# Norm and state-space scan of a two-model kernel merged into one block: the start state of each core's chunks as weighted sums, a scan over 17 columns, rotation tables kept in SBUF

## The chip, the cores and the metric

The kernel runs as one program on the 8 cores of one Trainium2 chip. The cores do not exchange data: each computes everything up to the scan for the whole sequence, and from there on only its own 128 of the 1024 positions (and 2 before them). The metric is the device time of the slowest core in microseconds (us).

## The reference, cut to what matters

A first block (mLSTM, differential attention, memory attention) gives x. The second block begins with a norm and a diagonal complex state-space model of 64 groups with 64 states and 16 channels each:

```python
h = modulate(rms_norm(x, norm1_g), sh1, sc1)                    # (1024, 1024)
u = h.reshape(bsz, seqlen, 64, 16)
mag = exp(lr * dt); abr, abi = mag * cos(li * dt), mag * sin(li * dt)
bu_re, bu_im = einsum('blgh,gph->blgp', u, bbar_re), einsum(..., bbar_im)
_, _, xr, xi = associative_scan(_ssm_combine, (a_r, a_i, bu_re, bu_im), axis=1)
y = einsum('ghp,blgp->blgh', c_re, xr) - einsum('ghp,blgp->blgh', c_im, xi)
y = gelu(y.reshape(bsz, seqlen, 1024) + d * h)
val, gate = split(y @ w_out, 2); mix = val * sigmoid(gate)      # then FFN, conv block, FFN
```

## The kernel before, in words

Channels lie on the 128 partitions, positions along the free dimension; `x1` holds x as 8 tiles of 128 x 1024. All state is fp32. Time is cut into 128 chunks of `STEP` = 8 positions; a core owns 16 chunks (`OWN_C`) and works on 17 columns (`WC`), the last chunk before its own included. Groups go in pairs (2 x 64 states on 128 partitions), 8 pairs to a pass, 4 passes.

**Projection** (`project_out`, L1008). 16 weight tiles, each with two halves of 18 matmuls of 128 x 512 in fp32r (L1182). ScalarE rounds a weight tile to its high part (`split`, L1099), VectorE subtracts for the low part (L1141), VectorE adds each half into `x1` (L1161). Between the halves each engine takes one round of a side program, `ScanPrep` (L676): `next(side)` once a half. Rounds 0 to 5 are small parameters; then `EACH` = 5 rounds a pass follow, overlapped by three (`parts`, L853): round k = 0, 1 the phases of 145 columns (L802 to L811), k = 2, 3 the two factors `ab`, k = 4 `bbar_apart`, k = 5, 6 TensorE transposes them (L994), k = 7 TensorE makes the kernels (L1002). ScalarE turns the phases into sine and cosine (L873 to L879) and stores them to DRAM (L866). There are 29 rounds for 32 halves. GpSimd makes `ca` (L946); for each pass after the first it waits for TensorE's kernels of the pass before, and only after all four passes does it sum the squares that ScalarE makes at tiles 9 to 15 (L1088, L1114). ScalarE's square m waits for the sum of m - 2, ahead of the next `split` in its order.

**Norms** (`norms`, L1226), a block of its own with a barrier of all engines behind it. TensorE sums the squares over the partitions; ScalarE takes Ln and Exp to get `both`, the two norms' joint factor (L1266, L1268). VectorE multiplies each of 8 tiles by it (L1322), ScalarE adds the shift (L1274), SyncE stores the tile to DRAM (L1356). A core cuts out its own 130 columns as a sum of 8 products with a 0/1 mask `pick` (L1311 on VectorE, L1345 and L1348 on GpSimd), because the program is the same on all cores. At its end SyncE issues the loads of pass 0.

**Scan** (`scan`, L1365). For each pass SyncE loads `scan_u` (8 transfers, L1207), `scan_g` (L1211), the tables (L1215) and the core's own 17 columns of them (L1216, rows of 68 bytes), `scan_ca` (L1219) and the Toeplitz kernels (8 transfers, L1222), with two buffers each, and after the last pass the first 8 tiles of the tail's weights. TensorE makes `scan_v` for all 128 chunks (L1434). VectorE turns it by the tables (L1498 to L1506), scans 1024 columns twice (L1509), picks the own columns with 8 masked sums (L1523), turns back (L1533, L1541). GpSimd picks the own input (L1577, L1580). TensorE then makes `scan_y`, 3 matmuls a group (L1453, L1455), ScalarE copies each of 4 banks (L1482), TensorE transposes (L1465), VectorE adds d * h (L1552), ScalarE applies gelu (L1487). TensorE's order is inputs(r), outputs(r - 1).

**Tail** (`second_tail`, L2297). Matmuls of 128 x 130 fp32 against a ring of 8 weight tiles (L2445).

## Time and profile before

| | us |
|---|---|
| median of 2 runs (1660.89 to 1685.54) | 1673.22 |
| the profiled execution | 1608.73 |
| its span, slowest core (core 1) | 1606.9 |
| busy in it: TensorE | 1301.9 (81%) |
| VectorE | 814.1 (51%) |
| ScalarE | 503.6 (31%) |
| GpSimd | 188.1 (12%) |

The spans of the 8 cores lie between 1595.2 and 1606.9 us, their mean granted clocks between 0.908 and 0.912. The profile comes from one execution, the times from others: the two runs are 52 and 77 us longer than it. Busy shares are averages over stages that are bound by different things, so the table says little about one stage; positions in time are counted from the start of the span.

### The profile page before, as it was taken

The numbers are of one execution on the slowest core, as the hardware profiler recorded it, in microseconds if no ns is written. First come the engines' busy times: TensorE is split into PE (matmuls) and PEld (weight loads), VectorE is DVE, ScalarE is ACT, GpSimd is POOL, SyncE is SP. The second block draws the span as 40 slices with busy tenths as digits, with TensorE's granted clock in tenths as the row PEclk, the third lists the DMA queues.
The fourth block names the chain that finished last, engine by engine and source line by source line (L and its number), as shares of the span: only waits on it lengthen the run. The fifth ranks groups of instructions, "written<-read, shape, count | busy, mean of one in ns | idle before, by whom it ended". The sixth has DMA issues, their size and how long they took to land. (4 is left out here: it accounts for less than half of the span.)

```text
span 1606.9 us, 19649 instructions; the slowest of 8 cores (1595.2 to 1606.9 us)
## 1 busy us (share of the span) xinstructions
PE 1301.9 (81%) x7782; PEld 1098.9 (68%) x7782; DVE 814.1 (51%) x1456; ACT 503.6 (31%) x957; POOL 188.1 (12%) x138
## 2 busy tenths in 40 slices
PE   3689979899968999999857677670376999999998
PEld 2577755777756777767635466550366999999998
DVE  2756845344424766766637898646695110032001
ACT  4522323555522444445541233225011210011010
POOL 0200000000010000000002244452732000000000
PEclk8799989999979999999978888895687999999999
DMA  6255530222217333323255333316998578877885
GB/s 186 80 175 179 170 135 14 80 66 66 92 58 242 102 111 107 128 81 112 82 162 205 136 134 128 123 56 170 203 189 223 195 249 289 286 246 249 299 285 172
DMA packets 105655, 251.66 MB, mean 157 GB/s; under 512 B 18518, under 2 KB 51926, under 8 KB 102872
## 3 DMA queue, kind: packets, MB, share of 16 engines
q1 hardware_dynamic: 99196, 221.23, 45.4%
q10 hardware_dynamic: 3456, 16.04, 2.8%
q0 software_dynamic: 2912, 13.14, 2.2%
q8 instruction: 62, 1.02, 0.3%
q14 instruction: 29, 0.24, 0.0%
HBM read 222.30 MB, written 28.07 MB: 156 GB/s over the span
## 5 line engine op out<-in xcount | busy, mean ns | idle before, releaser
L2445 PE MATMUL tail_acc<-tail_h,tail_ring 128*128 128x130 f32 (+1 forms) x1792 | 206.2, 279 | 7.1 <-ACT tail_h L2410 7.1
L2445 PEld LDWEIGHTS tail_acc<-tail_h,tail_ring 128*128 128x128 f32 x1792 | 205.7, 194 | 7.6 <-issue 7.6
L200 PE MATMUL diff_half<-hH,wH 128*128 128x512 f32 x256 | 109.0, 426 | 26.8 <-ACT diff_q L2036 9.2
L1182 PE MATMUL out_half<-out_mixH,out_wH 128*128 128x512 f32 x192 | 85.2, 444 | 37.5 <-DVE out_wL L1141 22.3
L200 PE MATMUL diff_half<-hH,wL 128*128 128x512 f32 x256 | 104.5, 408 | 0.0
L200 PE MATMUL diff_half<-hL,wH 128*128 128x512 f32 x256 | 104.3, 407 | 0.0
L2445 PE MATMUL tail_acc<-tail_g,tail_ring 128*128 128x128 f32 (+1 forms) x832 | 96.4, 275 | 0.0
L2445 PEld LDWEIGHTS tail_acc<-tail_g,tail_ring 128*128 128x128 f32 x832 | 94.7, 191 | 0.0
L138 DVE TENSOR_TENSOR wL<-w_stage,wH 128x1024 fp32r<-128x1024 f32 x44 | 55.7, 1272 | 71.2 <-ACT wH L133 62.3
L200 PE MATMUL mlstm_half<-hH,wH 128*128 128x512 f32 x192 | 80.2, 418 | 12.5 <-DVE wL L138 11.0
L2091 ACT ACTIVATE diff_p<-diff_scores,diff_max 128x128 f32<-128x128 f32 (+7 forms) x64 | 47.0, 741 | 128.5 <-DVE diff_max L2148 128.5
L2526 DVE TENSOR_TENSOR tail_g<-tail_acc,tail_gate 128x130 f32<-128x130 f32 (+1 forms) x44 | 12.9, 293 | 145.5 <-PE tail_acc L2445 145.5
L1182 PE MATMUL out_half<-out_mixL,out_wH 128*128 128x512 f32 x192 | 81.6, 425 | 0.0
L1182 PE MATMUL out_half<-out_mixH,out_wL 128*128 128x512 f32 x192 | 81.1, 423 | 0.0
L200 PEld LDWEIGHTS diff_half<-hH,wH 128*128 128x128 f32 x256 | 51.1, 200 | 41.8 <-issue 23.9
L200 PE MATMUL mlstm_half<-hL,wH 128*128 128x512 f32 x192 | 77.3, 403 | 0.0
L200 PE MATMUL mlstm_half<-hH,wL 128*128 128x512 f32 x192 | 77.2, 402 | 0.0
L314 DVE SCALAR_TENSOR_TENSOR diff_w_ada<-diff_w_ada,diff_c_rows 128x1024 f32<-128x1024 f32 x60 | 72.5, 1218 | 8.4 <-DMA diff_w_ada<-in_w_ada 8.3
L1182 PEld LDWEIGHTS out_half<-out_mixH,out_wH 128*128 128x128 f32 x192 | 40.0, 208 | 52.4 <-DVE out_wL L1141 24.0
L2205 PE MATMUL diff_scores<-diff_k,diff_q 128*128 128x512 f32 (+3 forms) x192 | 68.1, 491 | 4.2 <-ACT diff_p L2091 2.1
L802 POOL TENSOR_TENSOR prep_tca<-prep_pwr,prep_bc 128x1152 f32<-128x1152 f32 x8 | 19.3, 2410 | 397.8 <-DVEq L781 397.4
L1434 PE MATMUL scan_v<-scan_u,scan_g 128*64 128x128 f32 x256 | 23.0, 364 | 45.9 <-PEq L1249 20.8
(383 smaller groups left out, 2718.3 us busy)
## 6 DMA issues: line engine op xcount, KB each, us to landing
tail_ring<-in_w_ffn_in SPq DMA_DIRECT2D x88, 512.0 KB, 4.9
diff_w_ada<-in_w_ada SPq DMA_DIRECT2D x60, 512.0 KB, 4.1
w_stage<-in_w_in SPq DMA_DIRECT2D x36, 512.0 KB, 5.2
y_mlstm<-in_w_ada SPq DMA_DIRECT2D x36, 512.0 KB, 6.1
tail_ring<-in_w_ffn_out SPq DMA_DIRECT2D x32, 512.0 KB, 5.3
tail_ring<-in_conv_w_in SPq DMA_DIRECT2D x24, 512.0 KB, 5.1
tail_ring<-in_ssm_w_out SPq DMA_DIRECT2D x16, 512.0 KB, 8.4
prepared_tables<-prep_tables ACTq DMA_DIRECT2D x4, 1740.0 KB, 6.6
```

The costliest lines, as they stand in the source:

```text
L138: dve.tensor_tensor(self.wL[:, t % 2, :], self.stage[:, t % 2, :], self.wH[:, t % 2, :].bitcast(F32), ALU.subtract).then_inc(self.lo, 1)
L200: last = pe.matmul(bank(n, c0, c1), w[:, b, k * P:(k + 1) * P], s["rhs"](x, k)[:, c0:c1], start=(k == 0 and w is self.wH and x == 0), stop ...
L314: dve.scalar_tensor_tensor(out=wada[:, n % ADA_SLOTS, :], in0=wada[:, n % ADA_SLOTS, :], scalar=1.0, in1=cB[:, :], op0=ALU.mult, op1=ALU.m ...
L802: link(eng.tensor_tensor(o, x, y, op))
L1182: last = pe.matmul(banks[n % HALVES][:, :], w[:, t % 2, k * P:(k + 1) * P], x[:, k, b * BANK:(b + 1) * BANK], start=(k == 0 and x is mixH ...
L1434: last = pe.matmul(accV[i][e * HALF:(e + 1) * HALF, q * P:(q + 1) * P], G[:, b, i, q * P + e * HALF:q * P + (e + 1) * HALF], U[:, b, 2 * q ...
L2091: act.activation(pr[:, i % 2, m, 0:n], sc[m][:, 0:n], ACT.Exp, scale=SCALE, bias=mx[:, m:m + 1], accum_out=rs[:, m:m + 1]).then_inc(A.sem, 1)
L2205: last = pe.matmul(sc[m][:, c0:c1], qz[:, h % 2, m, j * P:n], kh[:, h % 2, c0:c1], start=True, stop=True)
L2445: last = pe.matmul(acc[t % NACC][:, s["c0"]:W], ring[:, n % RING, j * P:(j + 1) * P], s["rhs"][:, k, s["c0"]:W], start=(k == 0), stop=(k = ...
L2526: dve.tensor_tensor(gw[:, i, c0:W], sums(("ffn", n, 1, i))[:, c0:W], gate[:, i % 2, c0:W], ALU.mult).then_inc(ffn_v[n].sem, 1)
```

## The change

The two blocks `norms` and `scan` become one, `ssm`. In it the states are no longer scanned over all 128 chunks. For the 7 x 16 chunks that can lie before a core's own (`SUPERS`, `BACK`), the products of `scan_v` with decayed rotation tables are summed over 16 chunks (`inner`), and these 7 sums, weighted by a second table that is zero for what lies behind the core, give the state at the start (`outer`). A separate matmul makes the 16 own columns (`own` on TensorE), and the scan runs over 17 columns a pair. The tables have 41 columns a pair, are made in two halves in the side program of the projection and stay in SBUF. The own 130 columns of x and of `both` come from matmuls with a diagonal mask. `scan_y` takes 2 matmuls a group. `ca` is loaded by 4 transfers a pass that ScalarE issues. The modulation gains move to the projection's start. The order inside a pass and between the passes changes with the program texts below.

```diff
@@ side program of the projection
-    BEGIN, EACH = 6, 5
-    ROUNDS = BEGIN + EACH * PASSES + 3
+    BEGIN, TABLES, EACH = 6, 4, 3
+    ROUNDS = BEGIN + TABLES + EACH * (PASSES - 1) + 5
@@ ScalarE
-                    act.dma_start(self.env["tab_d"][r], self.tab[:, :, :]).then_inc(self.tab_out, 16)
...
+            if part is not None and part[1] == 0:
+                act.wait_ge(*self.RT.after("phase", half))
+                act.activation(sn, x, ACT.Sin).then_inc(self.AT.sem, 1)
+                act.activation(cs, x, ACT.Sin, scale=0.5).then_inc(self.AT.sem, 1)
...
+                act.activation(self.mag[:, :, :], self.mag[:, :, :], ACT.Exp, scale=float(STEP)).then_inc(self.AT.sem, 1)
@@ VectorE, second round of a half
+                    dve.wait_ge(*self.AT.after("mag", half))
...
@@ VectorE, factors of a pass
-                if k in (2, 3):
+                if k in (0, 1):
@@ project_out, VectorE
+                gains(dve)
                 split(0)
@@ ssm, SyncE
+                g(0)
+                toeplitz(0)
+                sp.wait_ge(constants, 1)
+                store(0)
+                store(1)
+                inputs(0)
+                g(1)
+                store(2)
+                store(3)
+                inputs(1)
+                toeplitz(1)
+                store(4)
+                store(5)
+                inputs(2)
+                g(2)
+                store(6)
+                store(7)
+                inputs(3)
+                g(3)
+                toeplitz(2)
+                toeplitz(3)
@@ ssm, TensorE
+                def take(dst, src):
+                    for n, c in enumerate([*range(1, CORES), 0]):
+                        h0 = 0 if c else HALO
+                        last = pe.matmul(dst[:, h0:W], diag[:, c, :], src[:, c * OWN + h0 - HALO:(c + 1) * OWN], start=(n == 0), stop=(n == CORES - 1))
...
+                    pe.wait_ge(*Q.after(f"u{CORES - 1}", r))
+                                last = pe.matmul(accO[e * HALF:(e + 1) * HALF, o:o + OWN_C],
+                                                 G[:, b, i, q * P + e * HALF:q * P + (e + 1) * HALF], u_w[:, b, 2 * q + e, 0:OWN_C], start=True, stop=True)
...
+                            pe.matmul(o, u_w[:, b, g, :], Tz[:, b, g, :], start=True, stop=False)
+                            last = pe.matmul(o, z_w[:, b, g // 2, g % 2, :], ca[:, b, g, :], start=False, stop=True)
...
+                    else:
+                        pe.wait_ge(*VX.after("own_h"))
...
+                inputs(0)
+                pe.wait_ge(*A.after("square"))
...
+                own(0)
+                for r in range(1, PASSES):
+                    inputs(r)
+                    outputs(r - 1)
+                    own(r)
+                outputs(PASSES - 1)
@@ ssm, ScalarE: both, states_out(0), shift 0 and 1, copies of the own x, shift 2 and 3,
@@ states_out(1), squares, rstd_own, shift 4 to 7, own h, then per pass:
+                for r in range(PASSES):
+                    for i in range(NY):
+                        act.wait_ge(*TY.after(f"y{i}", r))
...
+                    if r + 2 < PASSES:
+                        states_out(r + 2)
@@ ssm, VectorE
+                    dve.tensor_tensor(prod[0][:, :, :, 0, :], v[0], back[0], ALU.mult).then_inc(V.sem, 1)
...
+                        dve.reduce_sum(sums[:, i, :, :].rearrange("p q s -> p (q s)"), prod[i].rearrange("p q s u i -> p (q s) (u i)"), AX.X).then_inc(V.sem, 1)
...
+                for k in range(SLOTS):
+                    scaled(k)
...
+                inner(0)
+                scaled(4)
+                scaled(5)
+                outer(0)
+                own(0)
+                back(0)
+                inner(1)
+                scaled(6)
+                scaled(7)
+                own_h()
+                outer(1)
+                own(1)
+                back(1)
+                outputs(0)
+                for r in range(2, PASSES):
+                    inner(r)
+                    outer(r)
                     own(r)
                     back(r)
+                    outputs(r - 1)
+                own_x()
                 outputs(PASSES - 1)
```

## Rows read from the trace of the kernel before

In a timeline a row is start us, duration us, engine, line, operation, tiles, count, and in brackets the idle time before it and what ended it. PE is TensorE, PEld its weight load, DVE VectorE, ACT ScalarE, POOL GpSimd, SPq SyncE's issues.

**Rows 1.** Busy time in windows: end of projection, norms, scan.

```profile
core 1: us, PE busy (x) PEld busy (x) DVE busy (x) ACT busy (x) POOL busy (x), PEclk, DMA share, GB/s
894.00:1071.00 177.00, 136.20 (x624) 109.85 (x624) 125.89 (x116) 53.73 (x53) 63.95 (x26) 0.87 0.33 119
1071.00:1132.00 61.00, 9.18 (x24) 5.62 (x24) 38.96 (x46) 26.88 (x25) 24.43 (x10) 0.58 0.63 155
1132.00:1252.00 120.00, 75.25 (x704) 66.57 (x704) 87.62 (x117) 13.06 (x25) 53.97 (x68) 0.78 0.97 193
```

**Rows 2.** Chain that ended last, its first pieces: start, us, what.

```profile
1252.43 8.81 PE tail_acc L2445 x64
1261.46 3.58 PE tail_acc L2445 x32
```

**Rows 3.** Timeline of SyncE's queue in two passes.

```profile
1160.50 8.59 SPq L1207 DMA_DIRECT2D scan_u<-s_in  x8
...
1170.62 10.23 SPq L1216 DMA_DIRECT2D scan_turn_own<-prepared_tables  x1
...
1189.68 8.54 SPq L1207 DMA_DIRECT2D scan_u<-s_in  x8
```

**Rows 4.** Timeline of the norms and the scan's start.

```profile
1078.87 1.06 ACT L1268 ACTIVATE tail_ring<-tail_ring 128x1024 f32<-128x1024 f32 x1
...
1087.51 2.07 ACT L1274 ACTIVATE tail_ring<-tail_ring,mods 128x1024 f32<-128x1024 f32 x1 [7.58 <-DVE tail_ring L1322]
...
1109.32 3.76 SPq L1207 DMA_DIRECT2D scan_u<-s_in  x8
...
1132.06 5.55 PE L1434 MATMUL scan_v<-scan_u,scan_g 128*64 128x128 f32 x64 [20.82 <-PEq L1249]
```

**Rows 5.** Waits in 870 to 1071: us in total, times, longest us.

```profile
PE prep_transposed L994 <- issue: 20.8, 2, 12.9
...
PE out_half L1182 <- DVE out_wL L1141: 16.6, 3, 7.3
ACT squares L1114 <- POOL square_sums L1088: 14.9, 2, 13.1
```

**Rows 6.** VectorE groups by form, 834 to 1071: busy us, mean ns, idle before.

```profile
L811 DVE SCALAR_TENSOR_TENSOR prep_phase<-prep_phase 128x1160 f32<-128x1160 f32 x8 | 10.9, 1362 | 0.1
...
L802 DVE TENSOR_TENSOR prep_phase<-prep_v,prep_step_no 128x1160 f32<-128x1160 f32 x4 | 7.4, 1847 | 0.0
...
L808 DVE TENSOR_SCALAR prep_phase<-prep_phase 128x1160 f32<-128x1160 f32 x8 | 6.1, 765 | 0.3
```

**Rows 7.** Timelines of the projection, three engines: start us, us, what, idle before.

```profile
911.92 1.23 DVE L802 TENSOR_TENSOR prep_ab<-prep_phase 128x1024 f32<-128x1024 f32 x1
...
984.35 3.31 DVE L802 TENSOR_TENSOR prep_ab<-prep_phase 128x1024 f32<-128x1024 f32 x1
...
1006.43 3.68 PE L1002 MATMUL prep_transposed<-prep_ca,prep_bbar_apart 128*32 128x128 f32 x32
...
1064.68 0.69 DVE L1161 TENSOR_TENSOR x<-out_half,x 128x512 f32<-128x512 f32 x1 [3.51 <-PE out_half L1182]
```

**Rows 8.** DMA issues 1070 to 1256: count, KB each, median us to landing.

```profile
scan_u<-s_in SPq DMA_DIRECT2D x32, 128.0 KB, 7.9
```

**Rows 9.** GpSimd groups by form, 835 to 1256.

```profile
L1580 POOL TENSOR_TENSOR scan_u_own<-scan_u_own,scan_u_part 128x272 f32<-128x272 f32 x28 | 24.6, 878 | 2.2
...
L1577 POOL TENSOR_TENSOR scan_u_part<-scan_u,pick 128x272 f32<-128x272 f32 x28 | 21.1, 753 | 2.2
```

**Rows 10.** VectorE groups by form, 1071 to 1256.

```profile
L1523 DVE SCALAR_TENSOR_TENSOR scan_states_own<-x,pick,scan_states_own 128x272 f32<-128x272 f32 x28 | 17.8, 637 | 1.0
...
L1498 DVE TENSOR_TENSOR x<-scan_v,scan_tables 128x1024 f32<-128x1024 f32 x4 | 4.9, 1223 | 15.2 <-issue 15.1
```

**Rows 11.** VectorE groups, whole span: a reduction.

```profile
L586 DVE TENSOR_REDUCE mem_max<-mem_scores 128x8 f32<-128x2048 f32 x4 | 9.2, 2291 | 8.0 <-PE mem_scores L622 8.0
```

**Rows 12.** Timeline of ScalarE in the scan.

```profile
1191.08 0.59 ACT L1482 ACTIVATE x<-scan_y 17x512 f32<-17x512 f32 x1 [2.03 <-PE scan_y L1455]
```

More of the change, by code:

```diff
@@ L281, in build @@
             ring_landed = [sem(f"tail_w_landed{n}") for n in range(RING)]
[L282 to L285 removed]
+            ssm(nc, a, env, x1, acc, sq, xw, hw, yw, ring, ring_landed)
             second_tail(nc, a, {**env, "halo": pick[:, CORES:CORES + 1], "ring": ring, "ring_landed": ring_landed}, xw, yw, out)
@@ new lines, in _, with inputs @@
+                pe.wait_ge(constants, 1 + CORES)
+                for k in range(KD):
+                    last = take(picked(k), x1[:, k, :])
+                    if k % PICKED == PICKED - 1 or k == KD - 1:
+                        last.then_inc(PN.sem, 1)
+                pe.wait_ge(*A.after("both"))
+                take(both_w, both).then_inc(PN.sem, 1)
+                def inputs(r):
+                    b = r % 2
+                    pe.wait_ge(in_g[b], 16 * (r // 2 + 1))
+                    pe.wait_ge(in_u[b], 16 * STEP * (r // 2 + 1))
+                    if r:
+                        pe.wait_ge(*V.after("ii", r - 1))
+                    else:
+                        pe.wait_ge(*A.after("own2"))
+                    for i in range(2):
+                        for q in range(QPAIRS):
+                            for e in range(2):
+                                last = pe.matmul(accV[i][e * HALF:(e + 1) * HALF, q * P:q * P + USED],
+                                                 G[:, b, i, q * P + e * HALF:q * P + (e + 1) * HALF], U[:, b, 2 * q + e, 0:USED], start=True, stop=True)
+                    last.then_inc(TV.sem, 1)
@@ L1271, in _, with shift @@
+                def shift(k):
+                    act.wait_ge(*VX.after(f"scaled{k}"))
                     if k >= SLOTS:
@@ new lines, in _ @@
+                shift(0)
+                shift(1)
+                for b in range(PICKED):
+                    k0, k1 = b * PICKED, min(KD, (b + 1) * PICKED)
+                    act.wait_ge(*PN.after(f"own{b}"))
+                    act.activation(xw[:, k0:k1, :].rearrange("p k s -> p (k s)"),
+                                   accV[b // 2][:, b % 2 * BANK:b % 2 * BANK + (k1 - k0) * W], ACT.Copy).then_inc(A.sem, 1)
+                shift(2)
+                shift(3)
+                states_out(1)
@@ L1314, in _, with scaled @@
-                step(dve.memset(xw[:, :, :], 0.0))
-                step(dve.memset(both_w[:, :], 0.0))
-                take(lambda c0, c1: xw[:, :, c0:c1], lambda c0, c1: x1[:, :, c0:c1], range(HERE))
-                dve.wait_ge(*A.after("both"))
-                dve.wait_ge(*V.after("gains"))
-                for k in range(KD):
+                def scaled(k):
                     if k >= 2:
@@ L1350, in _ @@
-            @block.sync
-            def _(sp):
-                tables.g(sp, 0)
-                for k in range(KD):
-                    sp.wait_ge(*A.after(f"shift{k}"))
-                    sp.dma_start(env["h_d"][k * P:(k + 1) * P].rearrange("p j c -> p (j c)"), hs[:, k % SLOTS, :]).then_inc(h_out[k % SLOTS], 16)
-                for b in range(SLOTS):
-                    sp.wait_ge(h_out[b], 16 * KD // SLOTS)
-                tables.inputs(sp, 0)
-                tables.turns(sp, 0)
-                tables.outputs(sp, 0)
```

670 lines of the change are left out of this document (336 added, 334 removed).

## The prediction, made before the changed kernel ran

> **What bounds the kernel now.** I read the windows by stage first, then the chain of waits, then timelines inside the stages. The tail is one chain of matmuls on TensorE and starts at 1252.4 [rows 2]. Nothing of it is changed, so all that counts is when it can start. Before it lie two blocks of 61 and 120 us with TensorE busy for 9 and 75 of them [rows 1]. In the scan the DMA engines' share is 0.97 [rows 1]: the reader sees a stage bound by transfers. SyncE's queue shows it pass by pass: the inputs of two passes are issued 1160.5 and 1189.7, 29.2 us apart, and 10.2 us of that SyncE stands at the load of the core's own table columns [rows 3]. VectorE has 87.6 / 4 = 22 us of work a pass [rows 1], three quarters of the period.
>
> In the norms `both` is ready at 1079.9, the first tile's shift runs at 1087.5, because VectorE still cuts out own columns, the first input load is issued at 1109.3 and the first matmul of the scan runs at 1132.1, released by the block barrier, not by data [rows 4].
>
> The projection's last 177 us hold 136 us of TensorE [rows 1]. The gaps are waits for the side program: 20.8 us in two waits at the transposes, 16.6 in three for the low weights; ScalarE stands 14.9 us for GpSimd's sums [rows 5]. There VectorE sets the pace.
>
> **The change, part by part.** The sum is made against the profiled execution, 1608.7 us (1.8 outside its span).
>
> *Projection.* Removed on VectorE: the phases of 4 x 1160 columns, 10.9 + 7.4 + 6.1 = 24.4 us in three groups [rows 6], besides their fill. Added: the same steps on 2 x 656 columns, 24.4 x 1312 / 4640 = 6.9 us, some 5 us of small products, and two waits for ScalarE's five passes, about 4 us each (its 1024 columns take 1.06 [rows 4], and it changes tables); behind each wait stand the adds and the next low weights, and TensorE behind those. So rounds 6 to 9 cost nearly what they did. What remains is the order: the passes follow three halves apart, not five, and end at round 23, not 28. At full rate a half is 3.51 + 0.69 = 4.2 us [rows 7]. But GpSimd's products, which the kernels release, now come when VectorE makes factors and mixes: beside GpSimd one such product takes 3.31 us, alone 1.23 [rows 7]. Going through the rounds one by one I get the factor of pass 1 in round 14 contended, the six mixes half so, passes 2 and 3 contended in part, and the last kernels at half 23 at about 1006.5, where before half 23 also had its kernels, those of the third pass [rows 7]. Then it still had a pass to go and a gap of 12.9 us [rows 5]; now 3.7 us of kernels and nine halves remain: 1006.5 + 3.7 + 9 x 4.2 = 1048, against the last half's end at 1068.9 (its add is one half after the row of 1064.7 [rows 7]). Gain 20; bounds 0 (all saved goes to contention) and 35 (the three groups plus the 12.9 less what is added). GpSimd ends its products at about 999, so its sums come before ScalarE's third square needs one.
>
> The Trainium skill, page "SBUF — State Buffer", section "Who interferes with whom", speaks against this part: a Vector instruction with two SBUF inputs contends with a GpSimd one that reads SBUF, and the later waits. The trace agrees, 3.31 against 1.23 us.
>
> *The start of the merged block* (t = 0 at 1071.0). `both` is ready at 8.9 as before [rows 4]. VectorE no longer cuts out columns (four masked sums before the tiles), the gains are done earlier: costed at nothing, since they lie beside the column sums on TensorE, cover that stays. ScalarE first issues four loads of `ca`: the eight of the inputs, with as many bytes, take 3.8 us free and 8.6 under load [rows 3, 4]; I take 3.5, the DMA engines being lightly loaded. Shifts at 2.07: tile 0 ends at 14.6, tile 1 at 16.7. Stores landed at 21, loads issued till 25, landed 7.9 later [rows 8]: first matmul at 33, not 61. The 72 matmuls with the diagonal mask cost 3.58 / 16 = 0.22 us each, 16 us [rows 2]; they start at 5.4 and hide behind this wait; if the loads came sooner than 22, they would be the bound.
>
> *Chain of the passes.* TensorE's v takes 5.5 [rows 4], till 38.5. `inner` is four products of 896 columns from PSUM, 0.875 x 1.22 = 1.07 each [rows 10], and two reductions of 1792, 0.875 x 2.29 = 2.0 each [rows 11]: 8.3 us. The 22 small operations behind it hold half the columns or less of one at 0.64 [rows 10]; bounds 0.15 and 0.64; I take 0.25, so 5.5 in all, of which own and back are 4.3. The own matmul has no row: it loads the same weights as v for 16 columns, so 2 to 5.5; I take 4.5, nearest to v. It waits for GpSimd, 8 x (0.88 + 0.75) = 13 us from the input's landing [rows 9], so it runs 46.5 to 51 in pass 0, and v(1) to 56.5. `scan_y` goes from three matmuls a group to two: a bank of 2.62 [rows 12] to 1.75, four banks and the transposes 9.5.
> Pass 0 on VectorE: inner to 47, two tiles scaled, own and back to 57. Pass 1: inner to 65.3, two tiles, own h to 71.5, which ScalarE must shift (2.5) before it copies the first bank of pass 0; this new wait holds banks 2 and 3 and the transposes back until 79.5, and behind them own(1). From there the cycle is own 4.5, VectorE 4.3 beside v(r + 1) 5.5, outputs 9.5 = 19.5 us, instead of 29.2. Own(1) ends 84.5, own(2) 104, own(3) 123.5; back(3) 127.8, outputs 137.3, add and gelu 139.8. The tail starts at 139.8 instead of 181.4: gain 41.6.
> Transfers: SyncE waits for shift 5 (53) before the inputs of pass 2 (landed 70, needed 84.5) and for the banks of pass 0 before its Toeplitz kernels (landed 90, needed 109): hidden by that cycle. The weight ring comes at about 118, before 139.8. What is late next is TensorE and VectorE taking turns.
>
> Sum: 20 + 42 = 62; the profiled execution would be 1547. The median shown is 64.5 above the profiled execution of before; I keep the difference: 1673.2 - 62 = **1611**.
>
> **The rivals.** A: the projection gives nothing, as VectorE stays contended throughout and TensorE waits for factors until the last round. For it: DVE busy 126 of 177 us [rows 1] and the tripled products. Against: five rounds fewer at the end. Gain 42, 1631.
>
> B: the block stays bound by transfers. Per pass 4 MB remain of 5.8, all but `g` in rows of 512 bytes, and `ca` is split over partition halves; 29.2 x 4 / 5.8 = 20 us a pass if the mean rate holds, up to 27 if `ca` in short rows costs as much as inputs under load; ScalarE, blocked at its issues, holds the shifts. Then the tail starts at 33 + 4 x 27 + 15 = 156, gain 25, with the projection 45: 1628; with A, 1648.
> The Trainium skill, page "DMA: Bandwidth & Descriptors", section "Rules for kernel authors", says that transfers to two partition halves serialize and that more issuing engines add no bandwidth. No row here shows either; by it B gains weight.
>
> C, slower: `inner` runs at the contended price. GpSimd picks inputs for 13 of each 19.5 us. If its products and reductions took 3.31 / 1.23 = 2.7 times as long, inner is 22.4, 14 more a pass, 56 in all; with A's loss 42 - 56 = -14, so 1687. It decides from inner above 8.3 + 42 / 4 = 18.8 us. Against: products that read PSUM take 1.22 on average in four passes with GpSimd at work beside some [rows 9, 10].
> The same section of the "SBUF" page of the Trainium skill says that a Vector instruction with one SBUF input at most doesn't contend; by it C falls.
>
> D: VectorE and TensorE overlap more (small operations 0.15, own 2 us): 3 us a cycle and a projection gain of 30: 1673.2 - 85 = 1588.
>
> **How the numbers follow.** Forecast 0.62, A 0.15, B 0.14 (with or without A), C 0.04, D 0.05. The cases of 25 to 85 us gain reach from 1588 to 1648. The shown runs spread over 25 us, and the profiled execution lies 64 below them: a median nearer to profiled level is possible, hence the low end at 1540; the high end is 1650. About 2% (33 us) is what a measurement of this kernel can tell from no change. Faster by more: the forecast, D, most of A and half of B, 0.83; within: 0.13; slower: C, 0.04.
>
> **What would show it.** First `v` matmul about 33 us after the norm sums start; inner 8.3; from own(1) on a period of 19.5 with TensorE and VectorE in turn and the DMA share well below 0.97; the last half of the projection at about 1048. Wrong if the period follows the transfers, if own(0) waits for GpSimd later than 51, or if the projection's end doesn't move.

## The result, and the profile after

The changed kernel takes 1556.7 us (median of 12 runs, 1554.2 to 1663.8), the kernel before, in the same comparison, 1633.9 (10 runs, 1605.8 to 1754.5). Some executions of either kernel run several per cent longer, with a lower granted clock on one die; both runs shown beforehand were of that kind, and the ratio leaves such runs out: without them the kernel before lies at 1605.8 to 1610.1. The ratio is **0.970, 95% interval 0.9645 to 0.9754**: faster, by 2.5 to 3.6%. The forecast was 1611, range 1540 to 1650.

To see where the time went, each core's span is cut in four. The projection runs from its first matmul to the first one on the square sums, the block from there to the first matmul of the tail. The means over the 8 cores, in us:

| | starts at | projection | block | of it, to the first `v` | of it, from there | tail |
|---|---|---|---|---|---|---|
| before | 832.0 | 234.9 | 179.5 | 61.2 | 118.3 | 355.1 |
| changed | 831.9 | 219.7 | 144.2 | 35.7 | 108.5 | 353.2 |
| gain | | 15.2 | 35.3 | 25.5 | 9.8 | 1.9 |

The sum is 52.4; the two profiled executions, 1608.7 and 1557.2, differ by 51.5. On a single core the stages scatter: the projection starts between 828.8 and 835.4, and the block of before lasts from 176.2 to 185.3. The prediction had read core 1 alone (projection 237.1, block 181.4).

Most of the block's gain, 25.5 of 35.3, lies ahead of the first `v`. SyncE's queue in the kernel before, on core 1, behind the inputs of pass 0 that [rows 4] shows issued at 1109.32:

```profile
1113.75 7.95 SPq L1216 DMA_DIRECT2D scan_turn_own<-prepared_tables  x1
1121.75 3.37 SPq L1219 DMA_DIRECT2D scan_ca<-prepared_ca  x1
1125.16 6.16 SPq L1222 DMA_DIRECT2D scan_toeplitz<-prepared_kernels  x8
```

There the inputs went out 38.2 us into the block, behind the stores of all 8 tiles, and the first `v` ran 22.7 us later, when SyncE had issued its last load (1131.3) and the barrier opened. In the changed kernel (core 4) they go out at 22.4, behind the stores of two tiles, and `v` follows 13.6 us later without a barrier. These are readings of two timelines; no run puts the barrier or the stores back.

The busy time by windows of the changed kernel, on its slowest core: the end of the projection (177 us, as long as that of [rows 1]), the block until the first `v`, and the rest of the block.

```profile
core 4: us, PE busy (x) PEld busy (x) DVE busy (x) ACT busy (x) POOL busy (x), PEclk, DMA share, GB/s
881.60:1058.80 177.20, 141.40 (x644) 113.65 (x643) 128.09 (x120) 46.43 (x51) 76.93 (x33) 0.88 0.25 85
1058.80:1094.80 36.00, 19.81 (x152) 17.73 (x153) 5.05 (x4) 16.00 (x14) 3.23 (x11) 0.81 1.11 198
1094.80:1202.20 107.40, 68.00 (x848) 59.37 (x849) 76.62 (x148) 25.01 (x41) 47.14 (x67) 0.79 0.96 169
```

The reader is to see two things. The first `v` now comes after 36 us, not 61. And the DMA engines' share is still 0.96 to 1.11, where the prediction said it would be well below the 0.97 of [rows 1]: fewer bytes (169 GB/s for 107.4 us against 193 for 120), and yet the engines are as busy.

In the timeline of TensorE, a pass is `v`, the outputs of the pass before, and the own matmul (here passes 0 to 2; rows of y are left out but for the first behind each wait):

```profile
1094.81 4.83 PE L1410 MATMUL ssm_v<-ssm_u,ssm_g 128*64 128x112 f32 x64 [16.19 <-issue]
...
1107.36 3.60 PE L1426 MATMUL ssm_own<-ssm_u_own,ssm_g 128*64 128x16 f32 x64 [5.73 <-POOL ssm_u_own L1376]
1111.49 5.02 PE L1410 MATMUL ssm_v<-ssm_u,ssm_g 128*64 128x112 f32 x64 [0.52 <-issue]
...
1134.83 0.61 PE L1443 MATMUL ssm_y<-ssm_toeplitz,ssm_u_own 128*17 128x128 f32 x2 [12.03 <-ACT x L1520]
...
1141.84 2.04 PE L1426 MATMUL ssm_own<-ssm_u_own,ssm_g 128*64 128x16 f32 x64
...
1152.62 0.58 PE L1443 MATMUL ssm_y<-ssm_toeplitz,ssm_u_own 128*17 128x128 f32 x2 [5.62 <-DVE ssm_states_own L1611]
...
1162.76 2.04 PE L1426 MATMUL ssm_own<-ssm_u_own,ssm_g 128*64 128x16 f32 x64
```

From one own matmul to the next it is 20.92 us, where the prediction had 19.5. The 12.03 us behind `ACT x` are the forecast hold: ScalarE may copy the first bank of pass 0 only behind its other work. VectorE's timeline in the same pass shows the ring:

```profile
1143.93 0.88 DVE L1579 TENSOR_TENSOR ssm_own_products<-ssm_own,turn_tab 128x128 f32<-128x128 f32 x4 [11.62 <-PE ssm_own L1426]
...
1149.34 3.03 DVE L1611 TENSOR_TENSOR ssm_states_own<-ssm_own_back 64x136 f32<-64x136 f32 x4
...
1157.36 3.93 DVE L1553 TENSOR_REDUCE ssm_super_sums<-x 128x56 f32<-128x1792 f32 x2
...
1164.85 0.88 DVE L1579 TENSOR_TENSOR ssm_own_products<-ssm_own,turn_tab 128x128 f32<-128x128 f32 x4 [2.56 <-PE ssm_own L1426]
```

Own matmul 2.1, own and back on VectorE 8.7 (1143.93 to the outputs' start at 1152.62), outputs 10.1 until the next own matmul: 20.9. `inner` lies beside the outputs, and VectorE still waits 2.56 us behind it. From 1152.6 to 1156.0, behind a wait of 5.62, TensorE's granted clock is 0.50, the lower of its two levels (1.2 GHz; 1.00 is 2.4); there two matmuls of the outputs take 0.43 us from start to start, later 0.22, so that the outputs carry 1.7 us of the lower clock.

### The profile page after: what moved, and what is told of

It reads as the page before. It is cut to its first block and busy times, and to the rows that moved or that the text cites. A ratio compares the mean times of both kernels' runs of the same rounds, so it can differ in the third digit from the quotient of the medians.

```text
span 1555.3 us, 20191 instructions; the slowest of 8 cores (1544.0 to 1555.3 us)
## 1 busy us (share of the span) xinstructions
PE 1304.8 (84%) x8054; PEld 1102.7 (71%) x8054; DVE 759.1 (49%) x1449; ACT 496.1 (32%) x958; POOL 160.8 (10%) x138
## 5 line engine op out<-in xcount | busy, mean ns | idle before, releaser
L2533 PE MATMUL tail_acc<-tail_g,tail_ring 128*128 128x128 f32 (+1 forms) x832 | 96.4, 275 | 0.0
L204 PE MATMUL mlstm_half<-hH,wH 128*128 128x512 f32 x192 | 80.8, 421 | 13.4 <-DVE wL L142 11.9
L2614 DVE TENSOR_TENSOR tail_g<-tail_acc,tail_gate 128x130 f32<-128x130 f32 (+1 forms) x44 | 12.9, 293 | 145.5 <-PE tail_acc L2533 145.5
L1228 PEld LDWEIGHTS out_half<-out_mixH,out_wH 128*128 128x128 f32 x192 | 40.0, 208 | 56.7 <-DVE out_wL L1186 22.9
L204 PEld LDWEIGHTS diff_half<-hH,wL 128*128 128x128 f32 x256 | 51.4, 201 | 12.1
```

Source lines behind the costliest of these rows:

```text
L204: last = pe.matmul(bank(n, c0, c1), w[:, b, k * P:(k + 1) * P], s["rhs"](x, k)[:, c0:c1], start=(k == 0 and w is self.wH and x == 0), stop ...
L1228: last = pe.matmul(banks[n % HALVES][:, :], w[:, t % 2, k * P:(k + 1) * P], x[:, k, b * BANK:(b + 1) * BANK], start=(k == 0 and x is mixH ...
L2533: last = pe.matmul(acc[t % NACC][:, s["c0"]:W], ring[:, n % RING, j * P:(j + 1) * P], s["rhs"][:, k, s["c0"]:W], start=(k == 0), stop=(k = ...
L2614: dve.tensor_tensor(gw[:, i, c0:W], sums(("ffn", n, 1, i))[:, c0:W], gate[:, i % 2, c0:W], ALU.mult).then_inc(ffn_v[n].sem, 1)
```

## The experiments

Each is measured in the stages of the table above, as means over the 8 cores of its profiled execution, beside the changed kernel's 219.7, 144.2 and 1557.2 us. Times inside the block are counted from its start. Each but the last two has one or two executions, which is why the stages are compared and not the totals.

**k1_tables_last**: the table rounds at the end of the side program.

```diff
-        i = n - self.BEGIN
+        i = n - (self.ROUNDS - self.TABLES)
-        first = n - self.BEGIN - self.TABLES
+        first = n - self.BEGIN
```

> The four table rounds of the projection's side program come last (rounds 20 to 23) instead of first (6 to 9); nothing else differs from the changed kernel. The tables are first read in the merged block. Theory P (the projection's shortfall lies in the table rounds: two waits for ScalarE of 7.7 us and about 20 us of VectorE work at a place where TensorE waits for low weights, 8.7 and 5.2 us, and for the first factor, 5.5 us): the projection, 219.7 us on the mean of the cores, falls by 8 to 14, the block stays at 144. Rival C (contention with GpSimd sets the projection, wherever the tables stand): less than 3 us, because the products then collide earlier. Rival: the tables' two waits at the end, where ScalarE's squares and weight splits stand behind them, cost the same there: no change.

Measured: projection 223.3, 3.6 longer; block 144.9. Theory P, by which the table rounds ahead of the passes hold them up, falls. Between the two rivals this run does not decide: on core 4 TensorE still waits 7.9 us for low weights in the table rounds at the end (6.4 and 1.5), and the first transposes wait 12.2 instead of 5.5. Contention itself did not grow: what the 35 VectorE products of 1024 columns take above 1.22 us each comes on core 1 to 18.0 us here, 18.2 in the changed kernel and 24.4 in the kernel before.

**k2_no_pool_products**: GpSimd's products for `ca` only in pass 0.

```diff
+            if not r:
                 tt(tmp[0], pw[0], c[0], ALU.mult)
                 tt(tmp[1], pw[1], c[1], ALU.mult)
...
+            if not r:
                 tt(q4(self.ca[:, 0, :]), tmp[0], tmp[1], ALU.add)
```

> GpSimd makes the C times powers products of pass 0 only; for passes 1 to 3 it stores the same buffer again and only signals, so the output is not the reference's. All other engines do the same work. It measures the contention of VectorE and GpSimd in the projection. Theory P: contention costs the projection of the changed kernel 10 us or more (VectorE's 12 factor products and 4 mixes that now take 2.2 to 3.6 us instead of 1.22 lose about 25 us, of which TensorE has to wait for 10 to 15): 219.7 falls to 205 to 210. Rival (TensorE is not held by these, only by the table rounds before): under 4 us.

Measured: projection 203.4, 16.3 shorter; block 144.5; 1538.0 in all. VectorE's groups by form in the projection (line, engine, tiles, count, busy us, mean ns, idle before), first the changed kernel:

```profile
L1186 DVE TENSOR_TENSOR out_wL<-out_w_stage,out_wH 128x768 fp32r<-128x768 f32 x15 | 20.0, 1335 | 4.3 <-ACT out_wH L1131 4.2
L809 DVE TENSOR_TENSOR prep_ab<-prep_phase 128x1024 f32<-128x1024 f32 x8 | 16.3, 2035 | 0.3
L809 DVE TENSOR_TENSOR prep_phase<-prep_pwi,prep_bbar 128x1024 f32<-128x1024 f32 x8 | 15.8, 1977 | 0.3
...
L1192 DVE TENSOR_TENSOR out_mixL<-out_y,out_mixH 128x1024 fp32r<-128x1024 f32 x4 | 8.7, 2235 | 0.0
```

and without GpSimd's products:

```profile
L1188 DVE TENSOR_TENSOR out_wL<-out_w_stage,out_wH 128x768 fp32r<-128x768 f32 x15 | 16.2, 1078 | 5.3 <-ACT out_wH L1133 5.3
...
L809 DVE TENSOR_TENSOR prep_phase<-prep_pwi,prep_bbar 128x1024 f32<-128x1024 f32 x8 | 9.8, 1225 | 0.3
L809 DVE TENSOR_TENSOR prep_ab<-prep_phase 128x1024 f32<-128x1024 f32 x8 | 9.8, 1224 | 0.3
...
L1194 DVE TENSOR_TENSOR out_mixL<-out_y,out_mixH 128x1024 fp32r<-128x1024 f32 x4 | 4.6, 1220 | 0.4 <-ACT out_mixH L1141 0.4
```

The instructions of 1024 columns take 1.22 us alone and 2.0 to 2.2 in the mean of the changed kernel: 3.8 + 6.5 + 6.0 + 4.1 = 20.4 us in these four groups, and the stage gives back 16.3. The contention of [rows 7], in passes 1 to 3, thus costs the projection 16.3 us; it is more than the whole gain of this stage. No wait of TensorE in this stage names GpSimd on core 4, so it is VectorE through which the products act.

**k3_own_h_early** and **k8_scaled_early**: the own `h` ahead of the first `inner`; then also the scalings and shifts of tiles 4 to 7 (VectorE's side; ScalarE's order follows it).

```diff
+                own_h()            # k3 and k8
+                scaled(4)          # k8, as the next three
+                scaled(5)
+                scaled(6)
+                scaled(7)
                 inner(0)
```

> The own columns of h are scaled on VectorE before the first inner sums, where it idles for 27 us, and shifted on ScalarE right after the squares, instead of after the second inner sums. Theory H (the copies of pass 0's output banks wait for own h, 74 us into the block): outputs(0) no longer waits, the first copy of a bank comes at about 62 instead of 75 us into the block, own(1) follows 10 us earlier, and the block falls from 144 to 134, less 2.5 for own h itself being off the chain. Rival T (the passes wait for transfers, inputs of pass 2 are issued 65 us in and landed at 75 or so): the gain is given back by waits for transfers and the block stays within 3 us of 144.

Measured for k3: block 141.6, 2.6 shorter and not 10; 1560.4 in all. The hold only changed its owner. ScalarE's timeline, then TensorE's, on core 2:

```profile
1133.46 3.86 ACT L1483 ACTIVATE tail_ring<-tail_ring,mods 128x1024 f32<-128x1024 f32 x2 [15.19 <-DVE tail_ring L1534]
1137.12 1.08 ACT L1520 ACTIVATE x<-ssm_y 17x512 f32<-17x512 f32 x2
...
1137.78 0.61 PE L1443 MATMUL ssm_y<-ssm_toeplitz,ssm_u_own 128*17 128x128 f32 x2 [8.05 <-ACT x L1520]
```

The bank copies (L1520) stand behind the shifts of tiles 6 and 7 (L1483), and these wait for VectorE, which scales them only after the `inner` of pass 1.

> The own columns' h is finished before the first inner step, and so are the scalings of tiles 4 to 7 and their shifts, while VectorE and ScalarE wait for the first scan matmul anyway; the logarithm for the own columns comes behind them on ScalarE. Nothing is left out. Theory order (with own h early alone, ScalarE's bank copies of pass 0 still stood behind the shifts of tiles 6 and 7, which waited for the inner step of pass 1: 8.05 us of TensorE's time): TensorE goes through the outputs of pass 0 without the pause, own products of pass 1 start 8 to 11 us earlier, the block goes from 141.6 to 131 to 134 us, and the execution from 1560 to about 1550. Rival, loads: the first own matmul or the inputs of passes 1 and 2 take over as the bound, and the block stays at 138 or more. Rival, contention: the four scalings beside the masked sums and GpSimd cost VectorE so much that the first matmul of the scan moves back from 35.7 us by over 2 us.

Measured for k8: that pause is gone on every core, and the own matmul of pass 1 runs 67.9 us after the block's start on core 0 (70.4 on core 1), not 83 to 84. But the block is 141.1 in the mean (1552.5 in all), from 134.3 on core 0 to 147.2 on core 1: the rival of the loads. TensorE's waits on core 1 (us in total, times, longest):

```profile
PE ssm_v L1410 <- DMA ssm_g<-prepared_g: 16.6, 2, 12.1
PE ssm_y L1443 <- DMA ssm_toeplitz<-prepared_kernels: 7.7, 1, 7.7
```

Neither wait exists in the changed kernel. What the chain gains in pass 1, the transfers of passes 2 and 3 take back.

**k4_loads_later**: the Toeplitz kernels of pass 0 and its `ca` behind the stores and the inputs.

```diff
-                toeplitz(0)
                 sp.wait_ge(constants, 1)
                 store(0)
                 store(1)
                 inputs(0)
+                toeplitz(0)
```

> The Toeplitz kernels of pass 0 are issued after the inputs of pass 0, and ca of pass 0 after shift 3, instead of before the first stores of h. Theory Q (the first stores land 10 us after they are issued because 3 MB of loads in short rows stand before them): the first v matmul comes at 28 to 30 us into the block instead of 36, and the block is 4 to 7 us shorter as long as the later chain is not held by own h. Rival: stores land late for their own writes to DRAM, about as late as before: the first v stays at 35 or more, and the Toeplitz kernels, now later, are not missed.

Measured: the first `v` at 30.9 instead of 35.7, yet the block at 148.8, 4.6 longer; 1562.8 in all. SyncE's queue on core 0, where the block starts at 1056.2:

```profile
1076.44 9.03 SPq L1329 DMA_DIRECT2D ssm_toeplitz<-prepared_kernels  x8
1085.52 1.36 SPq L1321 DMA_DIRECT2D ssm_g<-prepared_g  x1
1086.92 1.15 SPq L1302 DMA_DIRECT2D s_in<-tail_ring  x2
1105.45 3.76 SPq L1313 DMA_DIRECT2D ssm_u<-s_in  x8
```

The first stores, now without those loads ahead of them, let the inputs of pass 0 go 5.5 us after their own issue (11.7 in the changed kernel on core 4): that part of the theory holds. But the stores of tiles 2 and 3 now go out beside the delayed loads, and the inputs of pass 1, which wait for them, are issued 18.5 us after those stores (1086.9 to 1105.4), in the changed kernel 11.9. They come 49.2 us into the block, against 40.7. A gain at one place of the queue was paid at the next.

**k6_reduce_twice**: both reductions of `inner` done a second time.

```diff
+                        dve.reduce_sum(sums2[:, i, :, :]..., prod[i]..., AX.X)
                         dve.reduce_sum(sums[:, i, :, :]..., prod[i]..., AX.X).then_inc(V.sem, 1)
```

> In each pass VectorE does the two long reductions of the inner step once more, into a spare tile that nothing reads: 3.93 us more of VectorE in each of the four passes, 15.7 us in all. Theory chain (after pass 0 the period is a ring own matmul, own and back on VectorE, outputs on TensorE; VectorE idles 2.4 to 2.6 us in it before it may start the own products): of the 3.93 us only 3.93 - 2.5 = 1.4 us shows in passes 2 and 3, nothing in pass 1 (11.6 us idle there), and in pass 0 about 4 us (TensorE's own matmul waits for GpSimd until after the reductions, so part of it is covered too): the block goes from 144.2 to 147 to 151 us and the execution from 1557 to about 1562. Rival, VectorE bound: the whole 15.7 us shows, block 160, execution 1573. Rival, transfers bound the period: nothing shows, block 144.

Measured: block 157.1, 12.9 longer; 1569.0 in all. On core 4 the own products of pass 1 start at 96.4 instead of 85.1: in the first two passes all 3.9 us show, twice, since ScalarE's shifts of tiles 6 and 7 wait for VectorE behind both (the other 3.5 us are a later start by 0.7, steps pushed beside GpSimd, such as 1.64 for 0.59 at the products of `outer`, and an own matmul of 2.8 for 2.0). From then on the period is 22.9 and 21.6 against 20.9 and 20.7, so 2.0 and 0.9 more (expected 1.4). VectorE is thus the bound up to pass 1, and later 2.0 and 0.9 of the 3.9 us show; the theory was near on the ring and wrong on the start, and the measured 12.9 lies nearer to the rival's 15.7 than to its own 3 to 7.

**k10_no_picks**: GpSimd picks no own input for passes 2 and 3; the old columns stay.

```diff
+                    if r >= 2:
+                        pool.wait_ge(*Q.after(f"u{CORES - 1}", r - 1))
+                        pool.memset(u_t[:, :, 0:1], 0.0).then_inc(Q.sem, 2 * CORES)
+                        continue
```

> GpSimd picks the core's own input columns only in passes 0 and 1; for passes 2 and 3 the old ones stay in the tile, so that GpSimd does nothing beside VectorE from about 75 us after the start of the block on. Theory contention: the own and back steps of passes 1 and 2, which take 8.6 us beside GpSimd and 4.4 in pass 3 without it, take 4.4 too; they lie on the ring that sets the period, so the block goes from 144.2 to about 136 and the execution from 1557 to about 1549. Rival, the steps are slow by themselves (short operations one behind the other, 3.0 us for the four small adds): they stay at 8.6 us and the block at 144. In both, the inner step, which reads PSUM, stays at 8.1 us.

Measured: block 139.5 in the mean, from 134.1 to 144.0 by core; 1552.8 in all. VectorE on core 0, pass 1:

```profile
1132.60 0.89 DVE L1583 TENSOR_TENSOR ssm_own_products<-ssm_own,turn_tab 128x128 f32<-128x128 f32 x4 [11.26 <-PE ssm_own L1430]
...
1135.75 1.27 DVE L1615 TENSOR_TENSOR ssm_states_own<-ssm_own_back 64x136 f32<-64x136 f32 x4
1137.05 1.04 DVE L1628 SCALAR_TENSOR_TENSOR s_y_own<-s_h_own,col,ssm_yt 128x128 f32<-128x128 f32 x4
```

and the outputs behind it, on TensorE:

```profile
1137.28 0.38 PE L1447 MATMUL ssm_y<-ssm_toeplitz,ssm_u_own 128*17 128x128 f32 x2 [1.61 <-DVE ssm_states_own L1615]
```

Own and back take 4.5 us (1132.60 to 1137.05); the four small adds of L1615 take 1.27, which took 3.03 in the changed kernel, and the whole step 8.5 there. The period on this core falls to 15.2 (1132.60 to 1147.85 and 1163.09), 5.7 less than 20.9. Of that, 4.0 are these steps. The other 1.7 are TensorE's: it now waits 1.61 us ahead of the outputs, not 5.62, its granted clock is 1.00 from 1137.3 to 1140.7, and two matmuls of the outputs take 0.22 us from the first on. So a wait on the ring is paid for twice. The first products, which read PSUM, take 0.88 us either way; `inner` takes 7.9 here, and 7.9 in passes 0 and 1 of the changed kernel, where GpSimd's picks run beside it. The Trainium skill, page "SBUF — State Buffer", section "Who interferes with whom", draws the line in the same place: an instruction with two inputs from SBUF contends, one with at most one does not, unless it runs in a 2-port mode. Contention is borne out, and the block is still 3.5 longer than its 136: only core 0 keeps the period of 15.2 to the end, on the others the last one is 17.6 to 24.0. On core 6 waits for the Toeplitz kernels (4.2 us) and `g` (1.8) take back a part.

**k7_tables_again**: the table loads of before, per pass, into tiles that nothing reads.

```diff
+                    sp.dma_start(again[:, :, :, :], t[:, :, :, 0:NSTEP]).then_inc(in_again, 16)
+                    sp.dma_start(again_w[:, :, :, :], t[:, 0:2, :, NSTEP:]).then_inc(in_again, 16)
...
                 inputs(1)
+                tables_again(1)
                 toeplitz(1)
```

> Undoes one part of the change: in each pass SyncE again issues a load of 1.5 MB in rows of 512 bytes and one of the core's 17 table columns in rows of 68 bytes, into tiles that nothing reads, between the inputs of the pass and what follows them in its queue. Theory transfers (the 10.2 us that SyncE stood at the short rows and the 0.97 share of the DMA engines were what bounded the scan before): inputs and g of pass 1 come some 10 us later, as do those of passes 2 and 3, which had 6 to 8 us of slack; the period goes from 20.8 towards the 29.2 us of before and the block from 144 to about 165 to 170; execution 1578 to 1583. Theory chain (the turn-taking of the engines bounds, and the period of before came from the work of VectorE and TensorE that the change cut): the loads hide in the slack, block at most 150, execution below 1563.

Measured: block **173.4**, 29 of the change's 35 us given back, with all of its engine work still in place; 1590.1 in all. SyncE's queue and TensorE's third `v` on core 4:

```profile
1138.63 8.76 SPq L1340 DMA_DIRECT2D ssm_turn_own_again<-in_w_ada  x1
1147.48 7.41 SPq L1324 DMA_DIRECT2D ssm_g<-prepared_g  x1
...
1161.59 5.35 PE L1425 MATMUL ssm_v<-ssm_u,ssm_g 128*64 128x112 f32 x64 [14.67 <-DMA ssm_g<-prepared_g]
```

TensorE waits 31.7 us for `g` on this core. The first `v` comes at 35.8, as in the changed kernel, so all 29 fall behind it. There the block takes 137.6 us, 19.3 more than the 118.3 of the kernel before: the run shows what these loads cost the changed kernel, in the queue or on the engines, but it does not undo the change. That they alone can set a period near the 29.2 of before is shown: from the third `v` to the fourth it is 30 to 33 us with the shorter engine work. How much of the 9.8 us gained behind the first `v` they account for, and how much VectorE's shorter scan, is not shown, nor which of the two loads counts, the 1.5 MB or the short rows; a kernel before without these loads was not run. The Trainium skill, page "DMA: Bandwidth & Descriptors", section "Rules for kernel authors", says that spreading transfers over the engines that issue them adds no bandwidth; `ca` moved to ScalarE's queue, and the share of 0.97 stayed at 0.96, but no run here tests it by itself.

**k11_queue_order**, **k14_g_ahead** and **k13_queue_own_first** start from k8 and reorder SyncE's queue: what waits on little goes ahead of what waits long.

```diff
                 inputs(1)
-                toeplitz(1)
                 store(4)
                 store(5)
-                inputs(2)
                 g(2)
+                toeplitz(1)
+                inputs(2)
                 store(6)
                 store(7)
+                toeplitz(2)
+                g(3)               # k14; in k11 and k13 it stays behind inputs(3)
                 inputs(3)
-                g(3)
-                toeplitz(2)
                 toeplitz(3)
```

> The early own h and scalings, and SyncE's queue in another order: behind the inputs of pass 1 come the stores of tiles 4 and 5 and g of pass 2, then the Toeplitz kernels of pass 1, the inputs of pass 2, the stores of tiles 6 and 7, the Toeplitz kernels of pass 2, and only then the inputs and g of pass 3. Nothing is left out, and as many bytes move. Theory order of the transfers (in the run before this one TensorE stood up to 16.6 us for g and 7.7 for Toeplitz kernels that SyncE had issued too late, behind waits, though the DMA engines had room for them): those waits shrink to under 4 us in all on every core, the block goes from 141.1 in the mean, with cores between 134 and 147, to 127 to 132 with little spread, and the execution from 1552 to about 1540. Rival, bytes (the DMA engines are full, and what comes earlier makes something else later): TensorE waits as long for DMA, under other names, and the block stays at 138 to 142.

Measured for k11: block 130.0 to 131.2 on five of the six cores 2 to 7 (137.1 on the sixth), as expected; on cores 0 and 1 it takes 141.0 and 138.2, at a granted clock of 0.72 in it against 0.82 on core 3. The same bytes in another order thus took 9 us off k8's 141.1 (131.7 in the mean of cores 2 to 7). TensorE's waits for `g` did not shrink below 4 us, as expected, but only to 3.9 to 12.0. The two executions took 1587.4 and 1649.9, not 1540, for reasons mostly outside the block: in the profiled one, cores 0 and 1 began their projection 30 us later than in the changed kernel.

k13 adds, on TensorE:

```diff
                     inputs(r)
-                    outputs(r - 1)
                     own(r)
+                    outputs(r - 1)
```

> As the other kernel of this call, and TensorE runs the own matmul of a pass right behind its v, ahead of the outputs of the pass before, so that the own steps of VectorE run beside those outputs and no longer in turn with them. Theory ring: the period of 20.8 us is own matmul 2.0, own and back 8.6, outputs 10.0, and now only VectorE's own sum stays in a row, inner 8.1, outer and sums 1, own and back 8.6, outputs 1.1, in all about 19: 1.5 to 2 us less a pass, 4 to 6 us less than the other kernel of this call, about 1535. Rival, bytes: nothing, the same time within 2 us. Rival, GpSimd: the own matmul now comes so early that it waits for GpSimd's picks (12 us from the input's landing), and TensorE stands there with the outputs queued behind: the block gets longer by 3 to 6 us.

Measured for k13: block 140.9; 1554.8 in all. The rival of GpSimd was right in kind and too small: 9 more than the 131.7 of k11's cores 2 to 7, where it said 3 to 6. TensorE's waits on core 3:

```profile
PE ssm_own L1426 <- POOL ssm_u_own L1376: 23.5, 4, 8.3
```

> The early own h and scalings and the new queue order of the run labelled k11, with g of pass 3 issued one place earlier still, ahead of the inputs of pass 3 (there TensorE stood 9.7 us for it: it was issued 87.7 us after the start of the block, behind the inputs' wait, and could have been at 77). Nothing is left out. Theory order of the transfers: the wait for g of pass 3 shrinks to under 3 us, the block goes from 130.5 on the undisturbed cores to 125 to 128, projection and tail stay at 219.7 and 353.2, so the execution is 1557 - 17 = 1540 and the ratio to the kernel before 0.955 to 0.96. Rival, bytes: the inputs of pass 3 land later by as much as g lands earlier, v of pass 3 runs no sooner, the block stays at 130 to 131 and the execution at 1544. In both it beats the change as it stands by 10 us or more.

Measured for k14, 4 runs: ratio to the kernel before 0.9654 (0.9571 to 0.9738). The block is 134.2 in the mean against 144.4 in the run of the unaltered change on the same chip, but it scatters from 130.1 to 139.5, and the spans of the profiled execution show what that does:

```profile
core 0: 1534.5 us, clock 0.928
core 1: 1549.1 us, clock 0.923
...
core 6: 1530.1 us, clock 0.931
```

The mean span is 1539.5, 9.1 below the 1548.6 of the unaltered change, but the time is that of the slowest core, 1549.1 against 1552.9. TensorE's waits on core 1 name no transfer, yet 35.1 us in three waits ahead of `v`; GpSimd, which reads the same inputs of pass 3, names it:

```profile
PE ssm_v L1410 <- issue: 35.1, 3, 17.2
```

```profile
1162.45 0.65 POOL L1371 TENSOR_TENSOR ssm_u_part<-ssm_u,pick 128x272 f32<-128x272 f32 x1 [18.62 <-DMA ssm_u<-s_in]
```

The fourth `v` runs 0.02 us after that row, 106.6 us into the block; on core 6, where the inputs land at 97.4, the block is 9.4 us shorter. On every core the block ends 32.5 to 34.1 us behind the fourth `v`. No wait for `g` is left, but the inputs of pass 3 land later than in k11 (on cores 2 to 7 at 97.4 to 104.5 against 93.5 to 100.5) and the fourth `v` runs no sooner: the rival of the bytes was right. I expected 10 us or more in the time and can show none; the interval holds the change's own ratio. Why the inputs land late on cores 1 and 7 and not on others stays open.

> The kernel of the change, unaltered, beside the one above on the same chip. The prediction carried the 64.5 us between the median shown of the kernel before and its profiled execution over to the changed kernel. Theory disturbed: those two runs were disturbed ones, the difference belongs to no kernel, and undisturbed executions of both lie at their profiled times: 1555 to 1560 here, 1604 to 1612 for the kernel before, ratio 0.965 to 0.975. Rival, level: ordinary executions without the profiler take 40 us or more above the profiled one, for both kernels alike.

**k15_change_again** (no edit), measured: 1554.5, 1554.7, 1558.4 and 1679.7; the kernel before on the same chip 1608.0 to 1610.1 in five of its seven, 1621.6 and 1640.6 in the others; ratio 0.9657 (0.9591 to 0.9723). All but the long ones lie at the profiled times, so no level of 64 us belongs to either kernel.

## Why the prediction was right or wrong

- **The step that failed is the last one**: "The median shown is 64.5 above the profiled execution of before; I keep the difference". The term measured nothing: 9 of the 12 runs of the changed kernel lie at 1554.2 to 1558.2, with the profiled execution at 1557.2, and k15 shows both kernels at their profiled times. The difference belonged to the two runs shown. Without that sentence the forecast would have been the sum's own 1547, 10 below the time that was measured and not 54 above. The text names the other reading as a reason for its low end, so it was seen and not chosen.
- **The sum behind it was 10 too large**: 62 forecast, 52.4 measured, 4.8 less in the projection and 6.3 less in the block. The 1.9 gained in the tail, which the prediction left unchanged, hide some of that.
- **Projection, 20 forecast, 15.2 measured.** Of the 4.8, 1.7 lie in the reading of one core: core 1 gained 16.9. The rest is a later end of the side program. The last kernels should have come 172.5 us after the projection's start (1006.5 on a core that starts at 834.0); they came at 174.6 to 177.8, and at 211 to 214 before. On core 4 four mixes took 8.7 us (4 x 2.2) and TensorE stood 5.6 for them. After the last kernels 43.9 us remain, nearly as forecast (3.7 and nine halves of 4.2, and the barrier). So the order was read rightly, fewer rounds and an earlier last kernel, and the side program took some 3 us more than forecast. The contention, which the forecast took in part, is the likely term; k2 prices that of passes 1 to 3 at 16.3. No run gives the removed rounds back, so that they are the cause of the 15.2 is argued from the timeline. Rival A, no gain, is refuted.
- **Start of the block.** `both` and the shifts came sooner than forecast (7.2 and 12.6 on core 4 for 8.9 and 16.7), but the stores took 10 us to land among the Toeplitz, `ca` and `g` loads issued ahead of them, as k4 shows. So the inputs of pass 0 were issued at 22.4, not 21, and the first `v` came at 36, not 33: two errors, the first of which hid most of the second.
- **`inner` 8.3 forecast, 7.9 measured**, also beside GpSimd in passes 0 and 1: rival C is refuted. The products read PSUM, and the two reductions, with one input in SBUF, also keep their 2.0 us each beside GpSimd.
- **The hold of pass 0's banks** came at the place named, first bank copy at 75.4 for 74, and the own matmul of pass 1 ended at 85.1 for 84.5. Two errors cancelled there: `v` of pass 0 later by 3, the own matmul 3.6 and 2.0 for 4.5.
- **The period, 19.5 forecast, 20.8 measured.** Own and back were put at 4.3, covered by `v` at 5.5. Alone they take 4.5 (k10), beside GpSimd 8.5, and they, not `v`, stand in the ring: 8.7 for 5.5. The outputs, 10.1 for 9.5, hold 1.7 at the lower clock, which the forecast did not know. The own matmul, 2.1 for 4.5, gave most of it back: luck, as far as the total goes. The forecast weighed contention for `inner`, where there is none, and forgot it for the small steps with both inputs in SBUF, where it is.
- **The gain of the block, 41.6 forecast, 35.3 measured.** Of the 6.3, 1.9 lie in the reading of one core (181.4 for a mean of 179.5), 2.7 ahead of the first `v` (35.7 for 33) and 1.7 behind it (108.5 for 106.8), where the two longer periods make 2.6 and small terms give 0.9 back.
- **What is late next** was said to be TensorE and VectorE in turn, with the DMA share well below 0.97. The first half is right, the second wrong: the share was 0.96, k7 shows that with the loads back the changed kernel's period would be 30 us and more, and k8 and k10 that transfers bind again as soon as the chain gets some 10 us shorter. Rival B had the mechanism for that, but not for this kernel: it put the tail at 156 us, and it came at 143.4 on core 4.

## What to carry to other kernels

Before adding the difference between a run's time and the profiled execution to a forecast, ask whether it is a level of the kernel or a disturbed run: here two runs that differed by 25 us from each other and by more than 50 from the profile were the latter. Price the contention of VectorE and GpSimd instruction by instruction, by whether both inputs lie in SBUF, the short ones and the copies included. And where the chain and the transfers end within a few us of each other, a shorter chain wins only together with a queue whose order puts the waits last, and then the slowest core, not the mean, sets the time. A run that adds removed work to the new kernel prices that work there; to say where a gain came from, compare also the stages that it left alone.

## What the runs showed of the hardware

- A 68-byte-row load of 17 columns a pair, of little over 0.1 MB, holds SyncE's queue for 6.8 to 9.8 us on core 4 of k7 (10.2 in [rows 3]), and a `g` load of 1 MB behind it 3.4 to 7.4, where its issue takes 0.3 to 2.0 in the changed kernel.
- The time from issue to landing depends on what else is in flight. In the changed kernel's block a 1 MB load of `g` lands in 10.6 us in the median and a 512 KB store in 10.5. The first two stores landed in 10.6 and 9.8 us behind the Toeplitz and `ca` loads, and in 4.4 and 3.6 in k4 without them (core 0); the next two took 10.6 and 11.4, and in k4, beside the delayed loads, 17.0 and 17.9.
- A short VectorE instruction that meets GpSimd stands until GpSimd's instruction ends. In the changed kernel, core 4, copies of 64x128 with one input in SBUF take 0.22 us alone (954.62) and 1.33, 2.20 and 2.69 from 948.29 on, each ending within 0.1 us of one of GpSimd's products:

```profile
951.89 2.69 DVE L971 COPY prep_bbar_apart<-prep_bbar 64x128 f32<-64x128 f32 x1
951.85 2.65 POOL L809 TENSOR_TENSOR prep_ca<-prep_tca 128x1152 f32<-128x1152 f32 x1
```

- The own matmuls of a pass, the same shapes each time, took 3.60 us in pass 0 and 2.04 later, `v` 5.02 in pass 1 and then 3.28. The granted clock was 0.50 (1.2 GHz) through the first and 0.64 through the 5.02, and 1.00 (2.4 GHz) through the 2.04 and 3.28 on core 4. Ahead of the slow ones TensorE had waited 16.2 us (until 1094.8) and 5.7 (until 1107.4); ahead of the fast ones it had been at work for 7 us.
